# Hybrid decoder trunk: finer stage boundary, activation tables loaded by hand

## What was changed

The boundary works on halves of 512 columns and quarters of 256 where it worked on 1024 and 512: the sum of squares of y is taken in two halves, the second added through the bias of the square root; the gate product is two; the scaling of x is split between ScalarE (low half) and VectorE (high half); shift, rounding and low part go by quarters. The column sums that stood between the last product of a stage and the first transposes now stand behind the transposes of tile 0. The transposes of tile 1 come two chunks later in the mixing, one in the FFN. Tables are loaded by explicit instructions at fixed places. The merge gates are computed as 1 + tanh(z/2) (halved later) where the exp and tanh table is loaded, as exp(-ln(1 + exp(-z))) where the exp and ln table is, and as a sigmoid at the last two. `C_FROM` is step 19, `C_TO` step 26.

```diff
+SILU, GELU, EXP_LN = "silu_and_others", "gelu_apprx_tanh_and_others", "natural_log_exp_and_others"
+SQRT, EXP_TANH, SIGMOID = "sqrt_and_others", "exp_and_others", "sigmoid_and_others"
...
+
+C_FROM = JOB_STEPS[3 * HEADS // 2]
+C_TO = JOB_STEPS[NJ // 2] + 1
...
-        def h_part(half, t):
-
-            return slice(0, P), slice(4 * half, 4 * half + 4), slice(t * P, t * P + P)
+        def h_part(q, t):
+
+            return slice(0, P), slice(2 * q, 2 * q + 2), slice(t * P, t * P + P)
+
+        def quarter(l, s, t, q):
...
                 else:
 
                     act.wait_ge(unit_used, used(l, (FFN_UNITS, FFN_UNITS + MIX_UNITS, LAYER_UNITS)[s] - 1))
-                act.activation(junk.rearrange("p (a b) -> p a b", b=512), ps[:, 2 * t:2 * t + 2, :],
-                               ACT.Square, accum_out=stat[:, 4 + t:5 + t]).then_inc(y_squared, 1)
-                act.wait_ge(y_squared, (l * NSUB + s) * 2 + t + 1)
-                act.activation(stat[:, 6 + t:7 + t], stat[:, 4 + t:5 + t], ACT.Sqrt, scale=1.0 / D,
-                               bias=eps_t[:, 0:1]).then_inc(yrms_done, 1)
+                act.activation(junk[:, 0:512], ps[:, 2 * t, :], ACT.Square, accum_out=stat[:, 4 + t:5 + t]).then_inc(y_squared, 1)
+                act.wait_ge(y_squared, y_bank(l, s, t, 0))
+                own.done(act.activation(stat[:, 8 + t:9 + t], stat[:, 4 + t:5 + t], ACT.Identity, scale=1.0 / D, bias=eps_t[:, 0:1]))
+                act.wait_ge(y_gated, (l * NSUB + s) * TOK + t + 1)
+                act.activation(junk[:, 512:D], ps[:, 2 * t + 1, :], ACT.Square, accum_out=stat[:, 10 + t:11 + t]).then_inc(y_squared, 1)
+                act.wait_ge(y_squared, y_bank(l, s, t, 1))
+                act.activation(stat[:, 6 + t:7 + t], stat[:, 10 + t:11 + t], ACT.Sqrt, scale=1.0 / D,
+                               bias=stat[:, 8 + t:9 + t]).then_inc(yrms_done, 1)
 
             def scale_x(l, s, t):
 
                 act.wait_ge(xinv_ready, (l * NSUB + s) * 2 + t + 1)
-                act.activation(xs[:, t, :], x[:, t, :], ACT.Copy, scale=stat[:, t:t + 1]).then_inc(xs_ready, 1)
-
-            def shift_high(l, s, t):
+                act.activation(xs[:, t, 0:512], x[:, t, 0:512], ACT.Copy, scale=stat[:, t:t + 1]).then_inc(xs_ready, 1)
+
+            def shift_quarter(l, s, t, q):
 
                 act.wait_ge(h_ps, (l * NSUB + s) * 4 + 2 * t + 2)
-                for c in range(4):
-                    kc = 4 + c
+                for kc in (2 * q, 2 * q + 1):
+                    c = kc - 4
                     ins = act.activation(hbuf[:, kc, t * P:t * P + P], ps[:, 2 * t + 1, c * P:c * P + P], ACT.Identity,
                                          scale=mod_a[:, s % 3, kc:kc + 1], bias=modc[:, s % 3, kc:kc + 1])
-                own.counted(ins)
-
-            def round_h(l, s, t, half):
-
-                part = h_part(half, t)
-                if half:
-                    act.wait_ge(act_own, own.n)
-                else:
-                    act.wait_ge(h32_ready, (l * NSUB + s) * 2 + t + 1)
+                own.done(ins)
+
+            def round_quarter(l, s, t, q):
+
+                part = h_part(q, t)
+                if q < 2:
+                    act.wait_ge(h32_ready, ((l * NSUB + s) * TOK + t) * 2 + q + 1)
                 act.activation(h_hi[part], hbuf[part], ACT.Copy).then_inc(hhi_ready, 1)
 
-            def sqrt_table():
-
-                own.done(act.activation(jst[:, 0, 11:12], eps_t[:, 0:1], ACT.Sqrt))
+            def high_h(l, s, t):
+
+                round_quarter(l, s, t, 0)
+                round_quarter(l, s, t, 1)
+                for q in (2, 3):
...
+                    shift_quarter(l, s, t, q)
+                    round_quarter(l, s, t, q)
 
             def boundary(l, s, k):
 
-                sqrt_table()
+                act.preload_act_table_set(SQRT)
                 rms_of_y(l, s, 0)
                 rms_of_x(l, s + 1, 0)
                 scale_x(l, s + 1, 0)
                 rms_of_y(l, s, 1)
                 act.wait_ge(mod_made, mods_before(l, s + 1))
-                round_h(l, s + 1, 0, 0)
-                shift_high(l, s + 1, 0)
-                round_h(l, s + 1, 0, 1)
+                high_h(l, s + 1, 0)
                 rms_of_x(l, s + 1, 1)
                 scale_x(l, s + 1, 1)
+                high_h(l, s + 1, 1)
                 hi_parts(l, k + 2)
-                shift_high(l, s + 1, 1)
-                round_h(l, s + 1, 1, 0)
-                round_h(l, s + 1, 1, 1)
                 hi_parts(l, k + 3)
 
             def ffn(l, f):
...
+            act.preload_act_table_set(SILU)
             for l in range(DEPTH):
                 ffn(l, 0)
                 boundary(l, 0, FFN_UNITS)
+                act.preload_act_table_set(EXP_TANH)
                 act.wait_ge(const_in, 6 * 16)
                 for p in range(MIX_UNITS):
                     v = kind_at(p)
...
                         act.activation(g_hi[:, :, :], g_raw[:, :, :], ACT.Copy).then_inc(bg_hi, 1)
                     if v == 6:
                         act.wait_ge(hid_ps, l + 1)
+                        act.preload_act_table_set(GELU)
                         act.activation(hid_rows, ps[0:2 * NCMP, MB, 0:2 * P].rearrange("n (k h) -> n k h", k=2),
                                        ACT.Gelu_apprx_tanh).then_inc(hid_ready, 1)
+                        act.preload_act_table_set(EXP_TANH)
                     if v == 7:
                         act.wait_ge(bg_ps, l + 1)
...
+                        act.preload_act_table_set(EXP_LN)
+                    if v == C_TO:
+                        act.preload_act_table_set(SIGMOID)
                     if 14 <= v < 32 and (v - 14) % 3 == 1:
                         it = (v - 14) // 3
                         for t in range(TOK):
...
+                            if v < C_FROM:
+                                act.activation(mg[:, t, :], ps[:, MB + t, :], ACT.Tanh, scale=0.5).then_inc(mg_ready, 1)
+                            elif v < C_TO:
+                                own.done(act.activation(mg[:, t, :], ps[:, MB + t, :], ACT.Exp, scale=-1.0))
+                                own.done(act.activation(mg[:, t, :], mg[:, t, :], ACT.Ln, bias=1.0))
+                                act.activation(mg[:, t, :], mg[:, t, :], ACT.Exp, scale=-1.0).then_inc(mg_ready, 1)
+                            else:
+                                act.activation(mg[:, t, :], ps[:, MB + t, :], ACT.Sigmoid).then_inc(mg_ready, 1)
                     jobs(l, p)
                     if v in (30, 32):
...
+                act.preload_act_table_set(SILU)
                 ffn(l, 1)
                 if l < DEPTH - 1:
                     boundary(l, 2, LAYER_UNITS)
-            sqrt_table()
+                    act.preload_act_table_set(SILU)
+            act.preload_act_table_set(SQRT)
             for t in range(TOK):
                 rms_of_y(DEPTH - 1, 2, t)
...
+                dve.wait_ge(xinv_ready, (l * NSUB + s) * 2 + t + 1)
+                dve.tensor_scalar(out=xs[:, t, 512:D], in0=x[:, t, 512:D], scalar1=stat[:, t:t + 1], scalar2=None,
+                                  op0=ALU.mult).then_inc(xs_high, 1)
+
+            def shift_quarter(l, s, t, q):
 
                 dve.wait_ge(h_ps, (l * NSUB + s) * 4 + 2 * t + 1)
-                for c in range(4):
+                for c in (2 * q, 2 * q + 1):
...
-                dve.wait_ge(hhi_ready, (l * NSUB + s) * 4 + 2 * t + half + 1)
-                part = h_part(half, t)
+            def low_quarter(l, s, t, q):
+                dve.wait_ge(hhi_ready, quarter(l, s, t, q))
+                part = h_part(q, t)
                 dve.tensor_tensor(h_lo[part], hbuf[part], h_hi[part].bitcast(F32), ALU.subtract).then_inc(hlo_ready, 1)
 
             def gate_copy(l, s):
                 dve.wait_ge(g_ps, l * NSUB + s + 1)
                 own.counted(dve.tensor_copy(gate_sb, ps[:, GU:GU + 2, :]))
 
-            def gated(l, s, t):
-
-                dve.wait_ge(y_squared, (l * NSUB + s) * 2 + t + 1)
-                dve.wait_ge(dve_own, own.n)
-                own.counted(dve.tensor_tensor(xs[:, t, :].rearrange("p (a b) -> p a b", b=512), ps[:, 2 * t:2 * t + 2, :],
-                                              gate_sb, ALU.mult))
+            def gated(l, s, t, half):
+
+                if half:
+                    if t == 0:
+                        dve.wait_ge(y_half, l * NSUB + s + 1)
+                    else:
+                        dve.wait_ge(unit_used, used(l, (FFN_UNITS, FFN_UNITS + MIX_UNITS, LAYER_UNITS)[s] - 1))
+                    dve.wait_ge(dve_own, own.n)
+                else:
+                    dve.wait_ge(y_squared, y_bank(l, s, t, 0))
+                hs = slice(512 * half, 512 * half + 512)
+                ins = dve.tensor_tensor(xs[:, t, hs], ps[:, 2 * t + half, :], gate_sb[:, half, :], ALU.mult)
+                if half:
+                    ins.then_inc(y_gated, 1)
+                else:
```

(95 more changed lines are left out.)

## The computation

```python
def sandwich(x, mod, i, ln_pre, ln_post, fn, res_w):
    shift, scale, gate = mod[:, i, 0][:, None, :], mod[:, i, 1][:, None, :], mod[:, i, 2][:, None, :]
    h = rms_norm(x, ln_pre[i]) * (1 + scale) + shift
    return x + res_w * gate * rms_norm(fn(h), ln_post[i])

def swiglu(h, w_gate, w_up, w_down):
    return (jax.nn.silu(h @ w_gate) * (h @ w_up)) @ w_down

def token_mixing(u, ...):
    ...
    y_a = swa_sink_attention(...)          # softmax in a window of 128
    y_b = nsa_attention(...)               # compressed (its MLP has gelu), selected and window softmax
    y_c = stick_breaking_attention(...)    # log_sigmoid, running sum, exp
    gates = jax.nn.sigmoid(proj("merge_gate")).reshape(bsz, s, N_BRANCH, D_MODEL)
    merged = (gates[:, :, 0] * (y_a @ w_branch[0]) + gates[:, :, 1] * (y_b @ w_branch[1])
              + gates[:, :, 2] * (y_c @ w_branch[2]))
    return merged @ w_out
```

## The kernel as it stood

| what | value |
|---|---|
| time, median of 3 | 1479.91 us |
| profiled execution: time, span | 1479.51 us, 1477.7 us |
| busy: PE, DVE, ACT | 1369.8, 994.6, 714.9 us |
| mean granted TensorE clock | 0.978 of full |
| table loads on ScalarE | 48, 1283 ns each |
| boundary FFN to mixing, 236 to 269 us: PE busy, granted clock | 28.95 of 33 us, 0.90 |
| boundary mixing to FFN, 546 to 575 us | 23.64 of 29 us, 0.94 |
| boundary between layers, 740 to 780 us | 34.67 of 40 us, 0.87 |
| softmax jobs with gates, 380 to 455 us | 67.81 of 75 us, 1.00 |
| stick-breaking jobs, 455 to 500 us | 35.40 of 45 us, 0.83 and 0.86 |
| FFN inside, 575 to 740 us | 163.98 of 165 us, 1.00 |

### Profiler output for the unedited kernel

One profiled execution on the slowest core, in us unless ns is written; L12 is line 12 of the kernel. 1 busy time (PEld: TensorE's weight loads), 2 busy tenths in 40 slices (PEclk: granted clock), 3 DMA queues, 4 the chain that ended last, 5 costly groups with the idle time before them and its releaser, 6 DMA issues.

```text
span 1477.7 us, 18579 instructions
## 1 busy us (share of the span) xinstructions
PE 1369.8 (93%) x7413; PEld 1152.2 (78%) x7413; DVE 994.6 (67%) x1411; ACT 714.9 (48%) x954; POOL 1.2 (0%) x9
## 2 busy tenths in 40 slices
PE   3799999999998898999989999989999889899998
PEld 2688888998776686888877888889977668778886
DVE  5677875587877655677745887656788766555453
ACT  3434434454676446343455343364466754543432
POOL 0000000000000000000000000000000000000000
PEclk9999999999999999999989999999999999999999
DMA  9898983844454443788817998637334545265550
GB/s 343 311 317 296 318 306 96 220 128 141 146 200 171 154 159 127 267 284 270 275 57 239 313 317 306 220 112 207 143 115 143 210 160 171 68 228 188 195 176 29
DMA packets 207813, 300.29 MB, mean 203 GB/s; under 512 B 11847, under 2 KB 153935, under 8 KB 205680
## 3 DMA queue, kind: packets, MB, share of 16 engines
q1 hardware_dynamic: 204760, 296.49, 59.2%
q10 hardware_dynamic: 2968, 2.62, 0.6%
HBM read 298.00 MB, written 1.07 MB: 202 GB/s over the span
## 4 chain that ended last, share of the span: by engine, by line
PE 73%; DVE 11%; ACT 9%; issue 4%; DMA 2%; SPq 1%; ACTq 0%; DVEq 0%
PE ps L1289 22%; PE ps L1291 22%; PE ps L1290 22%; ACT w_hi L556 3%; DVE w_lo L823 2%; PE ps L1302 2%; PE ps L1363 1%; DMA arena<-in_ada_w 1%; DVE arena L1269 1%; ACT arena L669 1%; PE ps L1328 1%; DVE arena L861 1%; DVE arena L879 1%; ACT arena L666 1%; DVE arena L1176 1%
## 5 line engine op out<-in xcount | busy, mean ns | idle before, releaser
L823 DVE TENSOR_TENSOR w_lo<-w_raw,w_hi 128x2048 fp32r<-128x2048 f32 x204 | 466.3, 2289 | 177.4 <-ACT w_hi L556 176.5
L556 ACT ACTIVATE w_hi<-w_raw 128x2048 fp32r<-128x2048 f32 x204 | 389.6, 1910 | 169.9 <-PE ps L1291 149.7
L1289 PE MATMUL ps<-w_hi,h_hi 128*128 128x512 f32 (+2 forms) x1056 | 412.0, 390 | 32.1 <-DVE h_lo L869 28.1
L1290 PE MATMUL ps<-w_lo,h_hi 128*128 128x512 f32 (+2 forms) x1056 | 403.5, 382 | 0.0
L1291 PE MATMUL ps<-w_hi,h_lo 128*128 128x512 f32 (+2 forms) x1056 | 403.4, 382 | 0.0
L1289 PEld LDWEIGHTS ps<-w_hi,h_hi 128*128 128x128 f32 x1056 | 203.8, 193 | 72.0 <-issue 36.8
L1291 PEld LDWEIGHTS ps<-w_hi,h_lo 128*128 128x128 f32 x1056 | 203.1, 192 | 38.5
L1290 PEld LDWEIGHTS ps<-w_lo,h_hi 128*128 128x128 f32 x1056 | 203.7, 193 | 34.9
L1289 PE MATMUL ps<-w_hi,act_hi 128*128 128x512 f32 x480 | 190.2, 396 | 0.0
L1291 PE MATMUL ps<-w_hi,act_lo 128*128 128x512 f32 x480 | 188.8, 393 | 0.0
L1290 PE MATMUL ps<-w_lo,act_hi 128*128 128x512 f32 x480 | 188.7, 393 | 0.0
(11 more groups left out here) (190 smaller groups left out, 1318.8 us busy)
## 6 DMA issues: line engine op xcount, KB each, us to landing
w_raw<-in_w_in SPq DMA_DIRECT2D x104, 512.0 KB, 4.5
arena<-in_ada_w SPq DMA_DIRECT2D x48, 1024.0 KB, 7.5
w_raw<-in_ffn_w_gate SPq DMA_DIRECT2D x88, 512.0 KB, 3.8
w_raw<-in_ffn_w_up SPq DMA_DIRECT2D x88, 512.0 KB, 5.0
w_raw<-in_ffn_w_down SPq DMA_DIRECT2D x88, 512.0 KB, 4.4
arena<-in_ada_w SPq DMA_DIRECT2D x24, 512.0 KB, 6.4
w_raw<-in_w_branch SPq DMA_DIRECT2D x24, 512.0 KB, 4.7
arena<-in_ada_w SPq DMA_DIRECT2D x16, 768.0 KB, 6.9
```

The costliest lines, as they stand in the source:

```text
L556: act.activation(w_hi[:, u % RING, :], w_raw[:, u % RAW, :], ACT.Copy).then_inc(hi_ready, 1)
L823: dve.tensor_tensor(w_lo[:, u % RING, :], w_raw[:, u % RAW, :], w_hi[:, u % RING, :].bitcast(F32), ALU.subtract).then_inc(lo_ready, 1)
L1289: pe.matmul(out_, lh, rh, start=first, stop=False, skip_group_check=True)
L1290: pe.matmul(out_, lh, rl, start=False, stop=False, skip_group_check=True)
```

## Measured

Change in run time: -0.82%.

The changed kernel takes 1467.45 us (median of 4 executions, 1467.06 to 1468.45) against 1479.74 us for the kernel before: ratio 0.9918, 95% interval 0.9900 to 0.9935. It is 12.3 us faster, where 30 us were forecast. The profiled execution has a span of 1466.7 us (1477.7 before) and a mean granted clock of 0.977 (0.978 before).

What follows compares the result with a forecast made beforehand. TensorE was taken to bound the kernel. Savings of 14 us at boundaries, 1.5 at the start, about 8 of the log-term wait, 3 at softmax jobs and gates, and 3 to 4 at Silu made about 30 us: 1450 us, range 1438 to 1465.

Steps and rivals of the forecast that it cites:

- The way to the first product of a stage: Stage boundaries: halves and quarters save 2.5 us at three boundaries and 1.5 us at the two behind the first FFN.
- The wait behind the first Silu: TensorE's 4.1 us wait for the gated product loses 3 to 4 us, since Silu's table now comes before the data.
- The log-term wait of the stick-breaking jobs: Mixing stages: the score sums' 23.3 us wait for log terms loses about 8 us through removed table loads.
- The softmax jobs and gates: Front of the softmax jobs and the gates: 3 us more saved; the gates' two added passes mostly hidden.
- The count of loads: ScalarE's table loads: 22 of 48 stay, 33 us of ScalarE less, but most hide behind TensorE.
- The clock: A calmer clock after shorter gaps could add some gain; no size given.
- The start: Kernel's start: 1.5 us more saved, beside the 14 us at the boundaries.

## Afterwards

### Why the prediction was right in its direction and wrong in its size

The main cause of the gain of 12.3 us is the finer boundary. Run without the tables and gates it gave a ratio of 0.9928 (0.9908 to 0.9948), most of the whole change's 0.9918. The hand-placed tables and new gates, run without the boundary, gave 0.9995 (0.9984 to 1.0006), which is nothing clear of the noise. Two things kept the gain below the 30 us forecast. What the tables gave was lost again where two hand-placed loads around the Gelu held up a copy that TensorE waits for. The main cause of the gain being 12 and not 25 us is one order within the new boundary: ScalarE rounds the third unit of weights behind the quarters of tile 1 and no longer in its pause ahead of them. With that one order put back the kernel took 1455.28 us, 12.2 us less than the changed kernel.

- **The way to the first product of a stage** was forecast to shorten by 14 us over five boundaries (its terms add up to 14.5), by halves and quarters. The mechanism holds and is larger than forecast: TensorE's wait for the low part of h fell from 28.1 to 6.4 us. Some of it only moved, as the transposes now wait 3.4 us at the boundaries where the column sums had filled the time.
- **The wait behind the first Silu** was forecast to lose 3 to 4 us because its table would be loaded before the data came. This is the step that failed worst, and no term of the forecast stood for what happened. The wait grew from 4.1 to 12.3 us. It is ended by VectorE, which must subtract two units of weights (4.49 us) ahead of the first gated product, and these could start only after ScalarE's rounding, which the new boundary moved back. The same 12.2 us stood in the kernel with the finer boundary and automatic loads, and the same 4.1 us as before in the kernel with hand-placed loads and the old boundary: the table load was never what ended that wait. The diff shows the moved line, and the prediction did not follow it.
- **The log-term wait of the stick-breaking jobs** was forecast to lose about 8 us of 23.3, by removing loads of 1283 ns. It lost 0.8 us, and a smaller wait ahead of the same sums 1.6 more (2.1 to 0.5 us). The first of the two loads of a pair of jobs had been hidden: in the kernel before, ScalarE loaded from 473.48 to 474.76 us while VectorE worked until 474.68 on the data that the exponential needed. The second had held VectorE up for 0.89 us only; that went, and 0.6 us was lost to the gate's extra passes ahead of it. From VectorE's first product of the pair (481.25 us before, 478.53 after) to the sums' start (490.25 and 487.52) lie 9.00 and 8.99 us of VectorE's own queue, which no table touches. Timeline of the changed kernel there, VectorE and then TensorE:

```profile
476.32 2.29 DVE L854 TENSOR_TENSOR w_lo<-w_raw,w_hi 128x2048 fp32r<-128x2048 f32 x1 [1.48 <-ACT w_hi L572]
478.53 0.55 DVE L1087 SCALAR_TENSOR_TENSOR arena<-ps,arena 128x384 f32<-128x384 f32 x1
...
481.58 2.35 DVE L1327 SCALAR_TENSOR_TENSOR arena<-arena,c_act 128x2048 f32<-128x2048 f32 x1
...
486.82 0.55 DVE L1107 TENSOR_TENSOR arena<-ps,arena 128x384 f32<-128x384 f32 x1
```

```profile
487.52 0.77 PE L1525 MATMUL ps<-arena,neg_tri 128*128 128x256 f32 x1 [5.91 <-DVE arena L1107]
```

- **The softmax jobs and gates** were to give 3 us more. By the times of the same products before and after, the two mixing stages lost 3.3 and 3.4 us at the Gelu, and gained 2.7 and 3.1 us from there to their ends. Of that gain 2.4 us are the log-term waits above, so about 3 us are left for this term, as forecast. The loss had no term in the forecast: it is the load for exp and tanh that was placed by hand ahead of a copy that TensorE waits for (1.78 us), with the clock at 0.94 over the 30 us around it. With the two loads set apart the kernel took 1462.27 us, 5.2 us less.
- **The count of loads** was right: 48 became 22. The forecast said that most of their 33 us would hide behind TensorE and booked 14.5 us for the tables. On the new boundary, with the loads around the Gelu apart, tables and gates were worth 7 to 9 us (1462.27 us against 1471.07 with automatic loads); as they stood in the changed kernel, nothing that is clear of the noise. The Trainium skill, in "ScalarE: Activation LUTs", section "What ACT_TABLE_LOAD costs", puts a switch at 1283 ns for the load and about 1380 ns for a drain. The trace agrees with the first number and not with the second: the load at 568.42 us was followed by the next Silu at 569.71, 1.29 us after its start, so the measured 1.3 us decides. The Trainium skill, in "ScalarE: Activation LUTs", section "Table sets: the hidden batching unit", says to batch calls by set, not by function. Here that took 26 loads away, and on the old boundary the time did not move (0.9995): in the two waits above VectorE ended most of the wait, and the loads at the Gelu cost time.
- **The clock** was named as a possible gain. Its mean did not rise (0.978 and 0.977), but that mean also counts stretches in which TensorE often stands still: from 33 to 55 us the clock was 0.61 with TensorE busy for 11 of 22 us; before the change it was 1.00 there, with 9.7 of 22. TensorE's busy time for the same matmuls fell by 3.8 us. The low stretches behind the old waits for h went, and others came behind the new waits.
- **The start** was forecast to gain 1.5 us; the first stage's gate stood 1.9 us earlier. Whether the change did this is open: in four other kernels with the same start it stood 0.1 to 1.7 us earlier than before.

In sum, 30 us were forecast: 15.5 at the start and the boundaries, 14.5 by the tables. The tables by themselves gave nothing that can be measured, since what they won was lost at the Gelu. The boundaries gave about 10 us, net of a loss of about 12 by the order of one rounding; 2.6 us of that loss needed a hand-placed load as well.

### What to carry to other kernels

When a step is cut finer, follow every other instruction of the same in-order engine: work that used to fill a pause must stay in the pause, and one rounding of 1.9 us placed a few lines too late cost as much as the whole change gained (12.2 and 12.3 us). Before counting removed table loads, ask for each what else the next instruction waited for; a load in a pause is free, and a load placed by hand can end up ahead of work that had passed it. Here the same count of loads was worth nothing clear of the noise or 7 to 9 us, by the place of two of them. A gap in TensorE's stream is worth its length and sometimes a stretch at the lower clock behind it, so small gaps between dense stretches are worth the search.

### What the runs showed of the hardware beyond the expectation

One order of ScalarE's queue moved waits of 7.2 us and the time by 12.2 us; 4.7 us of the difference are in the busy time of the same matmuls. From 327 to 331 us, behind the Gelu, the granted clock of the changed kernel was 0.57, close to the lower level of 1.2 GHz, and a product of 128x256 took 0.42 us, where the same products take 0.28 us at the full clock. The same wait of 1.78 us at the Gelu was followed by a low stretch in the changed kernel (0.94 over the 30 us shown above) and in the kernel with the tables alone (0.94), and by none in the kernel with the third unit put back:

```profile
313.00:343.00 30.00, 27.59 (x236) 25.88 (x235) 23.10 (x62) 16.28 (x33) 0.00 (x0) 1.00 0.29 91
```

So the length of one gap alone does not tell whether the clock falls behind it. Nor did a wait always come before: with both edits at once, the splitting of the fourth unit behind the first Silu and the loads around the Gelu apart, the clock was 0.66 from 738 to 748 us, while TensorE was busy for all 10 us:

```profile
738.00:748.00 10.00, 10.00 (x39) 8.20 (x38) 3.02 (x7) 1.97 (x6) 0.00 (x0) 0.66 0.17 66
```

What decides it in these kernels stays open.
